# Expert stage of a hybrid backbone step: every second weighted row summed on TensorE with diagonals, routing steps spread anew over VectorE

## The chip, the cores and the metric

The kernel is written in Bass and runs as one program on one NeuronCore of a Trainium2 chip. The metric is the device time of one execution in microseconds, median of several runs. The engines named below are TensorE (PE, with PEld for its weight loads), VectorE (DVE), ScalarE (ACT), GpSimd (POOL) and SyncE (SP), and 16 transfer engines (DMA) between memory (HBM) and the on-chip SBUF. TensorE writes to PSUM.

## What is computed

One inference step of a backbone of two layers over 128 context tokens and 512 latent tokens with 1024 channels. Each layer has four token mixers, a merge, and then a retrieval of experts by product keys. The change is in this last part. For each token and each of 8 heads, 16 experts out of 16384 are chosen; each chosen expert has a row in the table u and one in the table v, of 1024 float32 each:

```python
def block(xb):
    qh = (xb @ wq).reshape(t, PEER_HEADS, 2, half)
    s = jnp.einsum('thpd,hpnd->thpn', qh, keys)
    sv, si = lax.top_k(s, PEER_TOPK)
    cand = (sv[:, :, 0, :, None] + sv[:, :, 1, None, :]).reshape(t, PEER_HEADS, -1)
    best, pos = lax.top_k(cand, PEER_TOPK)
    e = jnp.take_along_axis(cidx, pos, -1)
    g = jax.nn.softmax(best, -1)
    act = jax.nn.gelu(jnp.einsum('thkd,td->thk', u_tab[e], xb))
    return jnp.einsum('thk,thkd->td', g * act, v_tab[e])
```

The result is scaled by a gate, added to ALPHA times the residual and layer-normalised.

## The kernel before, in words

Tokens lie on the 128 partitions; 640 tokens are five tiles. `build` runs the layers in a hardware loop, and in each, after the mixers, the merge and the query projection, `route_stage` chooses the experts of tile 0. Then `expert_stage` runs five times: the first tile, a loop over the three middle ones, and the last.

**Rows and slots.** A token has PICKS = 128 picks. Row n of a tile is, for every token at once, pick n of u (n < 128) or pick n - 128 of v: a gather of 128 rows of 4 KB, 512 KB, into one of SLOTS = 16 slots. Gathers are issued one by one by GpSimd (`gather`, L603, the operation at L605), each after the row 16 before it was used (the semaphore `s_used`, L613). The first 16 rows of the next tile are issued at the end of this one (L615 to L619), after the route has written its indices (`route.s.idx`), so each later tile finds them in place. `s_rows` counts what has landed.

**Scoring phase.** VectorE makes h from x, shift and scale (L641, L642) when all small loads are there (L640), then takes the 128 rows of u in turn: one fused multiply and sum for each (L654), which gives one score per token. A few short operations with a Tanh on ScalarE (L658 to L664) turn the scores into the weights `wt`.

**Summing phase.** VectorE takes the 128 rows of v in turn and adds each, times its weight per token, to one of two accumulators (L675, `sums[:, n % 2]`; the first two by L672). Then the two are added (L681), and gate, residual and norm follow (L682 to L684, `norm_steps`). SyncE stores the tile. All engines meet at a barrier between tiles.

**Routing of the next tile.** `Route.vector` is a generator that `expert_stage` steps on VectorE between rows: 16 searches for the best 16 of 128 scores (`top16`, L475), one sum of candidates (L488), 8 searches among 256, a step of small operations, and six steps on 128x2048 elements (compare, multiply, reduce, twice, L508 to L513), and the indices and the softmax. That makes 34 calls. Up to now one call stands at every sixth row (L649 and L666):

```python
if n >= SLOTS and n % 6 == 2:
    next(portions, None)
```

So 18 portions lie in the scoring phase, the others in the summing phase until they are used up. TensorE transposes the queries and multiplies them with the keys at the start of a tile (`Route.tensor`), ScalarE copies the results (`read_scores`) and later computes the exponentials (`exponentials`, L464). The last tile of a layer routes nothing.

## Time and profile before

| | |
|---|---|
| median of 3 runs | 11505.73 us |
| lowest, highest | 11464.73, 11508.0 us |
| span of the profiled execution | 11569.3 us |
| VectorE busy in it | 6635.5 us, 57% |
| TensorE busy | 4979.2 us, 43% |
| GpSimd busy | 4844.4 us, 42% |
| read from HBM, written | 1835.90 MB, 151.36 MB |

The span is that of one execution under the profiler, from its first to its last instruction; no other time was recorded for this execution, and the span lies 0.55% above the median of the runs. Busy times count instructions, not waits. In the trace each instruction has a line of the program, and idle time in front of it is given with what ended it. A gather's busy time on POOL is the writing of its descriptors, not the transfer.

### The profile page before, as it was taken

Reading aid. Unit: us, or ns where it says so; the run is one execution under the profiler, and the core shown is the slowest. Engines: PE = TensorE matmul, PEld = TensorE weight load, DVE = VectorE, ACT = ScalarE, POOL = GpSimd, SP = SyncE. Lnnn points to the kernel's source line nnn. Section 1 sums busy time; section 2 is a strip of 40 time slices with the busy share of each in tenths; the row PEclk is TensorE's granted clock in tenths of the full one; section 3 lists DMA queues with packets and bytes.
Section 4 is the critical chain, followed back from the end, with each engine's and each line's share of the span. In section 5 each row is a group of like instructions: output and inputs, shape, how many; then the busy total and the mean of one; then the engine's idle time right before and its main releaser. Section 6 shows DMA issues by size and latency. Waiting matters only on the chain. (4 is left out here: it accounts for less than half of the span.)

```text
span 11569.3 us, 78677 instructions
## 1 busy us (share of the span) xinstructions
PE 4979.2 (43%) x26538; PEld 4019.4 (35%) x26538; DVE 6635.5 (57%) x8797; ACT 1285.8 (11%) x1948; POOL 4844.4 (42%) x3168
## 2 busy tenths in 40 slices
PE   6998354358684000000069983553586740000000
PEld 3886354348633000000038763443586330000000
DVE  3332534542235988988933325345422459889888
ACT  0002222221110000000000022222221100000000
POOL 1320424422102776776713204244231027767766
PEclk8995677667787555555589956776687875555555
DMA  4320211220132999998943302102202239999989
GB/s 156 126 104 27 86 53 33 82 85 27 66 126 93 341 328 331 338 325 329 374 154 120 106 31 80 58 29 86 81 27 100 93 130 323 330 332 342 329 325 359
DMA packets 627902, 1985.29 MB, mean 172 GB/s; under 512 B 73397, under 2 KB 97845, under 8 KB 620729
## 3 DMA queue, kind: packets, MB, share of 16 engines
q0 software_dynamic: 368640, 1342.34, 31.6%
q1 hardware_dynamic: 258922, 638.85, 15.3%
q8 instruction: 160, 2.62, 0.1%
q14 instruction: 180, 1.47, 0.0%
HBM read 1835.90 MB, written 151.36 MB: 172 GB/s over the span
## 5 line engine op out<-in xcount | busy, mean ns | idle before, releaser
L605 POOL DMA_INDIRECT experts_row<-in_peer_u,expert_idx x1152 | 1502.8, 1305 | 863.3 <-issue 346.7
L654 DVE CUSTOM_DVE_ANT_0 expert_junk<-experts_row,expert_h 128x1024 f32<-128x1024 f32 x1280 | 1519.1, 1224 | 127.8 <-DMA experts_row<-in_peer_u,expert_idx 85.5
L675 DVE SCALAR_TENSOR_TENSOR expert_sums<-experts_row,expert_wt,expert_sums 128x1024 f32<-128x1024 f32 x1260 | 1565.1, 1305 | 29.8 <-remote 10.8
L605 POOL DMA_INDIRECT experts_row<-in_peer_v,expert_idx x1280 | 1359.8, 1062 | 485.2 <-issue 372.3
L334 POOL TENSOR_TENSOR proj_wl<-proj_w,proj_wh 128x4096 fp32r<-128x4096 f32 (+1 forms) x56 | 499.6, 8921 | 2227.1 <-DVE proj_wh L382 2227.1
L444 PE MATMUL expert_pt<-expert_ident,expert_q 128*128 128x128 f32 x128 | 29.2, 422 | 2680.6 <-DMA expert_iota<-in_iota 2680.6
L444 PEld LDWEIGHTS expert_pt<-expert_ident,expert_q 128*128 128x128 f32 x128 | 26.1, 226 | 2682.2 <-DMA expert_iota<-in_iota 2682.2
L311 PE MATMUL proj_ps<-proj_wl,proj_hT 128*128 128x512 f32 (+1 forms) x2240 | 882.6, 394 | 97.3 <-POOL proj_wl L334 97.3
L311 PE MATMUL proj_ps<-proj_wh,proj_hT 128*128 128x512 f32 (+1 forms) x2240 | 881.7, 394 | 0.0
L311 PE MATMUL proj_ps<-proj_wh,proj_hTl 128*128 128x512 f32 (+1 forms) x2240 | 881.1, 393 | 0.0
L187 PE MATMUL mod_ps<-mod_w,mod_c_in 128*2 128x512 f32 x384 | 173.9, 611 | 834.1 <-DMA mod_w<-in_w_mod 834.1
L324 DVE COPY proj_o<-proj_ps 128x512 f32<-128x512 f32 (+1 forms) x112 | 76.8, 686 | 750.7 <-PE proj_ps L311 750.7
L311 PEld LDWEIGHTS proj_ps<-proj_wl,proj_hT 128*128 128x128 f32 x2240 | 422.9, 189 | 197.4 <-issue 98.8
L311 PEld LDWEIGHTS proj_ps<-proj_wh,proj_hT 128*128 128x128 f32 x2240 | 422.9, 189 | 98.7
L311 PEld LDWEIGHTS proj_ps<-proj_wh,proj_hTl 128*128 128x128 f32 x2240 | 422.8, 189 | 98.8
L2122 POOL TENSOR_TENSOR rw_lev<-rw_nm,rres_levels 128x1024 f32<-128x1024 f32 x140 | 357.0, 2566 | 198.2 <-PE rw_ps L2036 178.4
L378 DVE SCALAR_TENSOR_TENSOR proj_dist<-proj_w 128x2048 f32<-128x2048 f32 (+1 forms) x112 | 288.3, 2574 | 241.3 <-PE proj_ps L311 238.9
L1444 POOL TENSOR_TENSOR gdn_lev<-gdn_a,gres_levels 128x512 f32<-128x512 f32 x140 | 214.9, 1549 | 495.2 <-DVE gdn_a L1477 432.7
L1626 POOL TENSOR_TENSOR hg_kl<-hg_kT,hg_ex 128x1024 f32<-128x1024 f32 x70 | 194.4, 2782 | 516.9 <-ACT hg_ex L1664 516.5
L187 PEld LDWEIGHTS mod_ps<-mod_w,mod_c_in 128*2 128x2 f32 x384 | 31.8, 86 | 974.4 <-issue 946.0
L2156 DVE TENSOR_TENSOR rw_invT<-rw_invT,rw_ps 128x512 f32<-128x512 f32 x120 | 82.6, 688 | 492.7 <-PE rw_ps L2045 492.7
L2112 POOL TENSOR_TENSOR rw_kd<-rw_x,rw_dec 128x1024 f32<-128x1024 f32 x10 | 23.6, 2364 | 776.0 <-ACT rw_emid L2085 776.0
(486 smaller groups left out, 11775.5 us busy)
## 6 DMA issues: line engine op xcount, KB each, us to landing
proj_w<-in_w_in SPq DMA_DIRECT2D x46, 2048.0 KB, 9.8
mod_w<-in_w_mod SPq DMA_DIRECT2D x24, 2048.0 KB, 7.8
scratch_PR<-proj_o SPq DMA_DIRECT2D x46, 1024.0 KB, 5.3
rprep_xs<-scratch_PR SPq DMA_DIRECT2D x30, 928.0 KB, 13.7
gprep_xs<-scratch_PR SPq DMA_DIRECT2D x30, 768.0 KB, 7.8
scratch_RQ<-rprep_res SPq DMA_DIRECT2D x10, 2304.0 KB, 7.2
merge_gates<-scratch_PR SPq DMA_DIRECT2D x10, 2048.0 KB, 7.3
experts_row<-in_peer_v,expert_idx POOLq DMA_INDIRECT x1280
```

Source lines behind the costliest of these rows:

```text
L187: mm = pe.matmul(ps[0:2, j % 2, :], c_in[:, k, :], w[:, j % 2, k, :], start=(k == 0), stop=(k == KD - 1))
L311: mm = pe.matmul(ps[:, m, 0:width], ours[:, k, m * P:(m + 1) * P], theirs[:, b, k, 0:width], start=(k == 0 and n_product == 0), stop=(k == ...
L324: copy(o[:, b, m, 0:width], ps[:, m, 0:width]).then_inc(s, 1)
L334: pool.tensor_tensor(w_low[:, b, :, cols], w[:, b, :, cols], w_high[:, b, :, cols], ALU.subtract).then_inc(s_low, 1)
L378: dve.scalar_tensor_tensor(out=dist[:, :, cols], in0=w[:, b, blocks, cols], scalar=4097.0, in1=w[:, b, blocks, cols], op0=ALU.mult, op1=AL ...
L605: pool.indirect_dma_start(out=row[:, n % SLOTS, :], out_offset=None, in_=e.peer_u if n < PICKS else e.peer_v, in_offset=bass.IndirectOffse ...
L654: dve.tensor_tensor_reduce(junk[:, n % 2], row[:, n % SLOTS, :], h[:], 1.0, 0.0, ALU.mult, ALU.add, hid[:, n:n + 1]).then_inc(s_used, 1)
L675: ins = dve.scalar_tensor_tensor(out=acc, in0=row[:, n % SLOTS, :], scalar=wt[:, k:k + 1], in1=acc, op0=ALU.mult, op1=ALU.add)
L1444: pool.tensor_tensor(of_dir(lev[:, v % 2], d), of_dir(a, d), over4(r.levels[:, v, d, :]), ALU.mult).then_inc(sd[d].lev, 1)
L1626: pool.tensor_tensor(kl[:, v % 2], kT[:], ex[:, v % 2], ALU.mult).then_inc(s.kl, 1)
L2122: pool.tensor_tensor(of_dir(lev[:, v % 2], d), of_dir(nm, d), over8(r.levels[:, v, d, :]), ALU.mult).then_inc(sd[d].lev, 1)
L2156: dve.tensor_tensor(part, part, change, ALU.add).then_inc(sd[d].xt, 1)
```

## The change

In the summing phase VectorE accumulates only the even picks, in two accumulators as before. For each odd pick k, ScalarE builds a 128x128 diagonal matrix from the identity (`eye`, a new load) times `wt[:, k]` in one of four buffers; TensorE multiplies it with the row, in two halves of 512 columns, and sums over all 64 odd picks in PSUM (`acc`). VectorE adds `acc` at the end (one operation more). GpSimd's wait for a free slot asks the semaphore of the engine that uses the row (`row_free`). In PSUM, the route's two tiles shrink from four banks to two each, and its transposes and products go through them in four groups. The routing portions are spread anew: 9 in the scoring phase (one for each 12 rows), 25 over the 64 even rows of the summing phase. The exponentials on ScalarE go between the diagonals, before that of pick 87.

```diff
-        self.pt, self.ps = st.ps("pt", [P, 4, CHUNK]), st.ps("ps", [P, 4, CHUNK])
+        self.pt, self.ps = st.ps("pt", [P, 2, CHUNK]), st.ps("ps", [P, 2, CHUNK])
...
+        for g in range(4):
+            if g >= 2:
+                pe.wait_ge(s.q, g - 1)
+            for c in range(4):
+                t = pe.transpose(self.pt[:, g % 2, c * P:(c + 1) * P], self.q[:, 4 * g + c, :], self.ident[:])
+            t.then_inc(s.t, 1)
+        for g in range(4):
+            pe.wait_ge(s.q, g + 1)
+            if g >= 2:
+                pe.wait_ge(s.sc, g - 1)
+            for c in range(4):
+                b = 4 * g + c
+                mm = pe.matmul(self.ps[:, g % 2, c * P:(c + 1) * P], self.qT[:, b, :], self.keys[:, b, :],
+                               start=True, stop=True)
+            mm.then_inc(s.mm, 1)
...
+PORTIONS = 34
+BEST_PORTION = 25
+EARLY = 9
+DIAGS = 4
+
+
+def later_portions(k):
+
+    return (PORTIONS - EARLY) * (k + 2) // PICKS
...
+        eye, diag = st.sb("eye", [P, P]), st.sb("diag", [P, DIAGS, P])
+        acc = st.ps("acc", [P, 2, CHUNK])
...
+        def row_free(eng, n):
+            k = n - PICKS
+            if k >= 0 and k % 2:
+                eng.wait_ge(s_mmused, k // 2 + 1)
+            else:
+                eng.wait_ge(s_used, n + 1 if k < 0 else PICKS + k // 2 + 1)
+
+        def arrived(eng, n):
+            eng.wait_ge(s_rows[n % SLOTS], turn * (16 * per_tile) + 16 * (n // SLOTS + 1))
...
+                ld(eye[:], e.ident)
...
-                        pool.wait_ge(s_used, n - SLOTS + 1)
+                        row_free(pool, n - SLOTS)
...
-                        pool.wait_ge(s_used, 2 * PICKS - SLOTS + n + 1)
+                        row_free(pool, 2 * PICKS - SLOTS + n)
...
+            @block.tensor
+            def _(pe):
+                if route_next:
                     route.tensor(pe)
+                for k in range(1, PICKS, 2):
+                    pe.wait_ge(s_diag, k // 2 + 1)
+                    arrived(pe, PICKS + k)
+                    for half in range(2):
+                        mm = pe.matmul(acc[:, half, :], diag[:, k // 2 % DIAGS, :],
+                                       row[:, (PICKS + k) % SLOTS, half * CHUNK:(half + 1) * CHUNK],
+                                       start=(k == 1), stop=(k == PICKS - 1))
+                    mm.then_inc(s_mmused, 1)
...
+                act.wait_ge(s_in, 16 * 8)
...
-                if route_next:
-                    route.exponentials(act)
+                act.wait_ge(s_wt, 1)
+                emitted = False
+                for k in range(1, PICKS, 2):
+                    if route_next and not emitted and EARLY + later_portions(k - 1) > BEST_PORTION:
+                        route.exponentials(act)
+                        emitted = True
+                    if k // 2 >= DIAGS:
+                        act.wait_ge(s_mmused, k // 2 + 1 - DIAGS)
+                    act.activation(diag[:, k // 2 % DIAGS, :], eye[:], ACT.Copy, scale=wt[:, k:k + 1])                       .then_inc(s_diag, 1)
...
-                dve.wait_ge(s_in, 16 * 7)
+                dve.wait_ge(s_in, 16 * 8)
...
-                    if n >= SLOTS and n % 6 == 2:
+                    if n >= SLOTS and (n - SLOTS) % 12 == 6:
...
-                step(dve.tensor_tensor(wt[:], wt[:], th[:], ALU.mult))
-                for n in range(PICKS, 2 * PICKS):
-                    if n % 6 == 2:
+                dve.tensor_tensor(wt[:], wt[:], th[:], ALU.mult).then_inc(s_wt, 1)
+                dve.wait_ge(s_wt, 1)
+                for k in range(0, PICKS, 2):
+                    n, j = PICKS + k, k // 2
+                    for _ in range(later_portions(k) - (later_portions(k - 2) if k else 0)):
                         next(portions, None)
-                    arrived(n)
-                    k = n - PICKS
-                    acc = sums[:, n % 2, :]
-                    if k < 2:
-                        ins = dve.tensor_scalar(acc, row[:, n % SLOTS, :], wt[:, k:k + 1], None, ALU.mult)
+                    arrived(dve, n)
+                    part = sums[:, j % 2, :]
+                    if j < 2:
+                        ins = dve.tensor_scalar(part, row[:, n % SLOTS, :], wt[:, k:k + 1], None, ALU.mult)
                     else:
-                        dve.wait_ge(s_used, n - 1)
-                        ins = dve.scalar_tensor_tensor(out=acc, in0=row[:, n % SLOTS, :], scalar=wt[:, k:k + 1],
-                                                       in1=acc, op0=ALU.mult, op1=ALU.add)
+                        dve.wait_ge(s_used, PICKS + j - 1)
+                        ins = dve.scalar_tensor_tensor(out=part, in0=row[:, n % SLOTS, :], scalar=wt[:, k:k + 1],
+                                                       in1=part, op0=ALU.mult, op1=ALU.add)
                     ins.then_inc(s_used, 1)
                 assert next(portions, None) is None
-                dve.wait_ge(s_used, 2 * PICKS)
-                acc = sums[:, 0, :]
-                step(dve.tensor_tensor(acc, acc, sums[:, 1, :], ALU.add))
-                step(dve.tensor_tensor(acc, acc, gate[:], ALU.mult))
-                step(dve.scalar_tensor_tensor(out=acc, in0=x[:], scalar=ALPHA, in1=acc, op0=ALU.mult, op1=ALU.add))
-                norm_steps(dve, step, s_var, s_std, acc, stats, mv, gamma, beta).then_inc(s_x, 1)
+                dve.wait_ge(s_used, PICKS + PICKS // 2)
+                out = sums[:, 0, :]
+                step(dve.tensor_tensor(out, out, sums[:, 1, :], ALU.add))
+                dve.wait_ge(s_mmused, PICKS // 2)
+                step(dve.tensor_tensor(out, out, acc[:].rearrange("p a b -> p (a b)"), ALU.add))
+                step(dve.tensor_tensor(out, out, gate[:], ALU.mult))
+                step(dve.scalar_tensor_tensor(out=out, in0=x[:], scalar=ALPHA, in1=out, op0=ALU.mult, op1=ALU.add))
+                norm_steps(dve, step, s_var, s_std, out, stats, mv, gamma, beta).then_inc(s_x, 1)
```

VectorE, start of the summing phase of a middle tile, before (`expert_cand` are the candidates of the next tile's route, `expert_best` its choice, `expert_sums` the two accumulators):

```order
L672 TENSOR_SCALAR expert_sums<-experts_row,expert_wt 128x1024 x2
L675 SCALAR_TENSOR_TENSOR expert_sums<-experts_row,expert_wt,expert_sums 128x1024 x4
L476 MAX expert_best<-expert_cand 128x8
L477 MAX_INDEX expert_pos<-expert_best,expert_cand 128x8
L478 MATCH_REPLACE expert_cleft<-expert_best,expert_cand 128x256
L479 MAX expert_best<-expert_cleft 128x8
L480 MAX_INDEX expert_pos<-expert_best,expert_cleft 128x8
L675 SCALAR_TENSOR_TENSOR expert_sums<-experts_row,expert_wt,expert_sums 128x1024 x6
```

And now (`expert_sc` are the next tile's scores, since the route is less far here):

```order
L717 TENSOR_SCALAR expert_sums<-experts_row,expert_wt 128x1024 x2
L481 MAX expert_sv<-expert_sc 128x8
L482 MAX_INDEX expert_si<-expert_sv,expert_sc 128x8
L483 MATCH_REPLACE expert_left<-expert_sv,expert_sc 128x128
L484 MAX expert_sv<-expert_left 128x8
L485 MAX_INDEX expert_si<-expert_sv,expert_left 128x8
L720 SCALAR_TENSOR_TENSOR expert_sums<-experts_row,expert_wt,expert_sums 128x1024 x3
L481 MAX expert_sv<-expert_sc 128x8
```

Six accumulations stood between two portions; now there are two or three, and each stands for two picks.

ScalarE, one middle tile from its first to its last operation, before:

```order
L459 COPY expert_qT<-expert_pt 128x512 x4
L462 COPY expert_sc<-expert_ps 128x512 x4
L631 ACTIVATE expert_th<-expert_cub 128x128
L467 ACTIVATE expert_ex<-expert_best 128x128
L635 ACT_TABLE_LOAD
L635 ACTIVATE expert_mv<-expert_mv 128x1
```

And now:

```order
L464 COPY expert_qT<-expert_pt 128x512 x4
L467 COPY expert_sc<-expert_ps 128x512 x4
L671 ACTIVATE expert_th<-expert_cub 128x128
L680 ACTIVATE expert_diag<-expert_eye,expert_wt 128x128 x43
L472 ACTIVATE expert_ex<-expert_best 128x128
L680 ACTIVATE expert_diag<-expert_eye,expert_wt 128x128 x21
L682 ACT_TABLE_LOAD
L682 ACTIVATE expert_mv<-expert_mv 128x1
```

The 64 diagonals stand between the Tanh and the square root of the norm, 43 of them ahead of the exponentials.

## Rows read from the trace of the kernel before

**Rows 1.** Page, parts 1 and 2: busy time, clock and DMA in 40 slices

```profile
PE 4979.2 (43%) x26538; PEld 4019.4 (35%) x26538; DVE 6635.5 (57%) x8797; ACT 1285.8 (11%) x1948; POOL 4844.4 (42%) x3168
...
DMA  4320211220132999998943302102202239999989
```

**Rows 2.** Stretches, scoring phase of the eight routing tiles, busy by engine

```profile
core 0: us, PE busy (x) PEld busy (x) DVE busy (x) ACT busy (x) POOL busy (x), PEclk, DMA share, GB/s
...
sum 1573.90, PE 61.66 PEld 59.95 DVE 1471.51 ACT 45.03 POOL 1252.76; mean PE 7.71 PEld 7.49 DVE 183.94 ACT 5.63 POOL 156.60
```

**Rows 3.** Stretches, summing phase of the same eight tiles

```profile
4354.80:4564.70 209.90, 0.00 (x0) 0.00 (x0) 199.23 (x218) 2.10 (x4) 147.64 (x141) 0.50 0.95 357
...
sum 1668.70, PE 0.00 PEld 0.00 DVE 1593.90 ACT 16.84 POOL 1176.36; mean PE 0.00 PEld 0.00 DVE 199.24 ACT 2.10 POOL 147.04
```

**Rows 4.** Stretches, both phases of the two tiles without routing

```profile
5428.10:5608.80 180.70, 0.00 (x0) 0.00 (x0) 158.12 (x258) 0.00 (x0) 140.65 (x117) 0.50 0.91 331
5608.80:5790.50 181.70, 0.00 (x0) 0.00 (x0) 172.32 (x145) 1.80 (x3) 127.93 (x124) 0.50 0.94 364
11190.20:11381.80 191.60, 0.00 (x0) 0.00 (x0) 157.28 (x258) 0.00 (x0) 148.48 (x121) 0.50 0.90 325
11381.80:11553.00 171.20, 0.00 (x0) 0.00 (x0) 169.09 (x145) 1.79 (x3) 114.69 (x120) 0.50 0.94 371
```

**Rows 5.** Timeline, scoring: start us, us, engine, line, operation

```profile
4198.99 1.22 DVE L654 CUSTOM_DVE_ANT_0 expert_junk<-experts_row,expert_h 128x1024 f32<-128x1024 f32 x1
...
4200.19 1.99 POOL L605 DMA_INDIRECT experts_row<-in_peer_u,expert_idx  x1 [0.30 <-issue]
...
4202.48 0.94 POOL L605 DMA_INDIRECT experts_row<-in_peer_u,expert_idx  x1 [0.30 <-issue]
```

**Rows 6.** Timeline, summing with a routing step

```profile
4460.79 2.27 DVE L513 TENSOR_REDUCE expert_ids<-expert_hot 128x128 f32<-128x2048 f32 x1
4462.10 0.94 POOL L605 DMA_INDIRECT experts_row<-in_peer_v,expert_idx  x1 [0.30 <-issue]
...
4470.36 2.28 DVE L508 TENSOR_TENSOR expert_hot<-expert_partf,expert_iota 128x2048 f32<-128x2048 f32 x1
4470.42 3.03 POOL L605 DMA_INDIRECT experts_row<-in_peer_v,expert_idx  x1 [0.30 <-issue]
```

**Rows 7.** Groups of one summing phase: busy us, mean ns, idle before

```profile
L675 DVE SCALAR_TENSOR_TENSOR expert_sums<-experts_row,expert_wt,expert_sums 128x1024 f32<-128x1024 f32 x126 | 155.9, 1307 | 3.1 <-remote 2.3 <-DVE expert_pos L480 0.2 <-DVE expert_hot L508 0.2
L605 POOL DMA_INDIRECT experts_row<-in_peer_v,expert_idx x123 | 130.8, 1064 | 49.8 <-issue 34.8 <-DVE expert_sums L675 14.9
```

**Rows 8.** Group of the same in a tile without routing

```profile
L605 POOL DMA_INDIRECT experts_row<-in_peer_v,expert_idx x58 | 63.2, 1089 | 17.7 <-issue 17.7
```

**Rows 9.** Timeline, TensorE at the full clock, merge stage

```profile
3329.50 13.04 PE L779 MATMUL merge_ps<-merge_wb,merge_yT 128*128 128x512 f32 x30
```

**Rows 10.** Timeline, a weight load between the first matmuls of the kernel

```profile
32.49 0.13 PEld L187 LDWEIGHTS mod_ps<-mod_w,mod_c_in 128*2 128x2 f32 x1 [0.72 <-issue]
```

**Rows 11.** Stretches of three other stages: busy TensorE and its granted clock

```profile
37.00:92.00 55.00, 51.06 (x119) 9.52 (x117) 4.75 (x7) 0.00 (x0) 0.00 (x0) 1.00 0.73 257
920.00:1120.00 200.00, 176.59 (x552) 124.91 (x552) 57.56 (x117) 52.49 (x118) 0.00 (x0) 0.50 0.01 4
1855.00:1899.00 44.00, 29.34 (x237) 26.95 (x235) 27.44 (x16) 10.33 (x13) 33.01 (x12) 1.00 0.00 1
```

**Rows 12.** Timeline, end of a tile

```profile
5773.24 0.97 POOL L605 DMA_INDIRECT experts_row<-in_peer_v,expert_idx  x1 [0.30 <-issue]
5781.04 1.22 DVE L681 TENSOR_TENSOR expert_sums<-expert_sums 128x1024 f32<-128x1024 f32 x1
...
5789.24 1.22 DVE L560 TENSOR_TENSOR expert_sums<-expert_sums,expert_beta 128x1024 f32<-128x1024 f32 x1
```

**Rows 13.** Timeline, from one tile to the next

```profile
4141.73 0.33 SPq L598 DMA_DIRECT2D scratch_X<-expert_sums  x1
4146.62 0.35 SPq L586 DMA_DIRECT2D expert_idx<-scratch_EIDX  x1
```

32 lines of the change are left out of this document (9 added, 23 removed).

## The prediction

> **What bounds the kernel now.** I read the page's busy times first, then stretches by phase, then waits and timelines inside a phase. No engine is the bound of the whole: VectorE is busy for 57% of the span, and the transfer engines are full only in the two expert sections, slices 14 to 20 and 34 to 40 [rows 1]. The change touches nothing but these, so the sum is made there, tile by tile. A layer has five tiles; four of them also route the next tile. A tile is a **scoring phase** (rows 0 to 127 of peer_u, each a dot product on VectorE) and a **summing phase** (rows 128 to 255 of peer_v, each an accumulation on VectorE).
>
> Scoring takes 1573.9 / 8 = 196.7 us in a routing tile, with VectorE busy 183.9 [rows 2]. Summing takes 1668.7 / 8 = 208.6 us, with VectorE busy 199.2: 95% [rows 3]. In the two tiles without routing the phases take 180.7 and 181.7, and 191.6 and 171.2 [rows 4]. So VectorE is nearly full while it sums. But GpSimd, which issues each gather, is close behind. A gather that nothing disturbs is 0.94 us and 0.30 us of issue, 1.24 us [rows 5]. While the dot products run back to back it takes 1.99 us, and the next starts 2.29 us after it, the time of two dot products. So in scoring, GpSimd is held up by VectorE and VectorE then waits for rows: without routing it is busy for only 158 of the 181 and 192 us [rows 4]. It is a pair, not one engine.
>
> In summing this hold is weak, except where a routing step with two large inputs runs: the gather beside the 128x2048 multiply or compare takes 3.03 us, the one beside the reduction of the same size 0.94 [rows 6]. Over one summing phase GpSimd's gathers cost 1.064 + 34.8 / 123 = 1.35 us each, and it waits another 14.9 us in total for VectorE to free a slot [rows 7]. That is the proof that VectorE is the bound there, and also how small the room below it is: 125 gathers of the tile are still to be issued when the phase begins (141 counted in the stretch, less the 16 of the next tile), and at 1.35 us these alone are 168 of the 208.6 us.
>
> **The change, step by step.**
>
> *Summing on VectorE.* 64 of the 128 accumulations go, each 1.307 us [rows 7]: 84 us less. Nine of 18 routing portions come over from scoring. A portion costs (183.9 - 157.7) / 18 = 1.5 us by the difference of the busy times [rows 2, 4], so 13 us more. VectorE would need 199.2 - 84 + 13 = 128 us. It stops being the bound, and what is late next is the supply of rows.
>
> *Supply of rows.* What a gather will cost is shown by no row, since no stretch has accumulations on every second row. Below, it is GpSimd's own 1.24 us. Above, it is the stretch where VectorE accumulated without pause and GpSimd was waiting for nothing: (63.2 + 17.7) / 58 = 1.40 us [rows 8]. The transfers give a third figure: 371 GB/s at a share of 0.94 [rows 4] is 395 GB/s at a full share, and 512 KB are then 1.33 us. I take 1.33 us, near the middle of the two and at the transfers' own figure; both ends go into the range. So 125 x 1.33 = 166.3 us. The four large routing steps add 3.03 - 0.94 = 2.09 us each [rows 6]. Before, 16 buffered rows hid this; now GpSimd has no such lead, so 8.4 us are on the path.
>
> The Trainium skill (GPSIMD Engine Reference, Key points) says that GpSimd shares its SBUF interfaces with VectorE and contends with its instructions that have two SBUF inputs. For the large multiply the trace agrees (3.03 us). For the accumulation, which also has two such inputs, it agrees only by some 0.1 us, since a gather beside it averages 1.06 us. By that rule half the accumulations gone would bring a gather to 1.24 us, and the sum below would be 11250 us.
>
> *TensorE.* Each odd row takes two matmuls of 512 columns, that is four records with weight loads. At the full clock, 2.4 GHz, 30 such records take 13.04 us [rows 9], so a row takes 1.74 us, and one comes every 2 x 1.33 = 2.66 us. At 1.2 GHz a record's pitch is 0.13 + 0.72 = 0.85 us [rows 10] and a row takes 3.40 us, more than 2.66. Which level is granted is the main doubt. In the modulation stage TensorE began at the low pitch and then ran 55 us at 1.00; a stage that kept it busy for 29.3 of 44 us (67%) held 1.00 as well, but the attention stage held 0.50 at 88% busy, with narrow matmuls [rows 11]. The new work is 512 columns wide and 1.74 / 2.66 = 65% busy, like the second of these. I take the full clock. TensorE is then beside the transfers, and only its last row counts.
>
> *ScalarE.* 64 diagonals of 128x128, four ahead. ScalarE was busy 2.1 of 209 us there [rows 3], so I cost them at nothing: even 1 us each would fit under 2.66 us. Its wait for the exponentials comes before the diagonal of row 87, where VectorE, no longer late, has done that step already.
>
> *End of the phase.* The last gather ends at 5774.2 and the last accumulation starts at 5781.0 - 1.3 = 5779.7, so landing is 5.6 us; from there the old tail, first addition included, is 5790.5 - 5781.0 = 9.4 us [rows 12]. In the new tail the addition of the two halves hides beside TensorE's last row and the addition from PSUM takes its place. Phase: 166.3 + 8.4 + 5.6 + 1.7 + 9.4 = 191.4 us, against 208.6: **17.2 us less**.
>
> *Scoring.* Nine portions fewer. VectorE would save 13 us, but it waits for GpSimd anyway. The tiles without any routing are 16.0 and 5.1 us shorter [rows 2, 4], half of their mean is **5.3 us less**; 0 and 8 are the ends.
>
> *Between tiles.* The next tile's 16 gathers used to be issued while VectorE drained its buffer. Now they start when the last peer_v gather is out: 16 x 1.24 = 19.8 us, landed 5.6 later, at 25.4. The tail, and 4.9 us from the store to the next stage's first load [rows 13], end at 5.6 + 1.7 + 9.4 + 4.9 = 21.6 us. So the gathers take the queues from the loads that VectorE waits for during 3.8 us: **3.8 us more**, between 0 and 8. The route index, now ready only near row 122, could delay the first of them by about a microsecond; it is in that range. The extra load of the identity and the route's smaller PSUM (four groups pass through two banks) are in the first 20 us, before the first portion asks for scores: nothing.
>
> *Sum.* Routing tile: -17.2 - 5.3 + 3.8 = -18.7 us, times 8 is -149.6. Tiles without routing: 124 x 1.33 + 16.7 = 181.6 (was 181.7) and 120 x 1.33 + 16.7 = 176.3 (was 171.2), +5.0. Together -144.6 us, which is 1.25% of the profiled span of 11569.3. That span lies 0.55% above the median of the runs, 11505.7 us, so I take the share of the median: **11362 us**.
>
> **The rivals.** About 0.5% (58 us) is what a measurement of this kernel can tell from no change.
>
> *TensorE stays at 1.2 GHz* (the slower side). 64 x 3.40 = 217.6, with 9.4 of tail and 1.5 for the first row, 228.5 us a phase: +19.9 - 5.3 = +14.6 for eight tiles and +46.8, +57.3 for the others, +221 in all, so 11725 us. It decides once the mean cost of an odd row passes 2.66 us, that is a mean clock under 0.65. For it speaks attention's 0.50 at 88%; against it the other two stages [rows 11], and that a TensorE which fell behind would be fully busy. Chance 0.06. The Trainium skill (TensorE: Matmul & The Clock Gate, HAM oscillation) describes matmuls that wait for a transfer before every tile and fall back to the half clock each time. This change has that form, and by that rule the time is this rival's; the 67% stage speaks against it.
>
> *GpSimd is not freed.* Gathers stay at 1.40 us (+8.8), scoring gains nothing (+5.3), the gap costs 8 (+4.2): a routing tile is then 0.4 us shorter than before, and the two others together 22 longer: 11525 us. The 1.99 us of scoring speaks for it, the low density of accumulations against it. Chance 0.18 that it goes over half of this way, which is above 11448.
>
> *GpSimd is wholly freed.* 1.24 us a gather (-11.3), 8 in scoring (-2.7), no cost between tiles (-3.8): -36.5 x 8 - 17 = -309 us, so 11198. Chance 0.12 for under 11230.
>
> **How the numbers follow.** The forecast has 0.60; 0.04 is left to what I have not seen, half of it on either side. Faster by over 0.5% (under 11448) is 0.60 + 0.12 + 0.02 = 0.74, the unfreed GpSimd 0.18 is about the same, and slower is 0.06 + 0.02 = 0.08. The range leaves out TensorE at the half clock and the outermost part of either GpSimd case: 11215 to 11510.
>
> **What would show it.** In the changed profile: the summing phase near 191 us, VectorE busy near 130 of it; GpSimd waiting for no slot, its gathers at 1.33 us with issue; granted clock 1.00 in summing, and a TensorE row at 1.74 us; scoring near 191 us; some 4 us more between tiles. It would be wrong if the clock stayed at 0.50 in summing, if gathers cost 1.40 or 1.24, or if a wait for diagonals or for TensorE's slots showed up on GpSimd.

## The result, and the profile after

| | us |
|---|---|
| before, median of 5 runs (lowest, highest) | 11493.54 (11464.73, 11508.0) |
| after, median of 5 runs (lowest, highest) | 11574.33 (11552.47, 11597.5) |
| after / before | 1.0070, 95% interval 1.0051 to 1.0089 |
| span of the profiled execution, after | 11572.5 |

The change makes the kernel **slower by 0.7%**, 81 us. The forecast was 11362 us. The profiled execution's own time is 11574.33 us, 1.8 us above its span.

The page of the changed kernel, its busy line and four of its groups, answers to [rows 1, 7]:

```profile
PE 6264.0 (54%) x29098; PEld 4483.5 (39%) x29098; DVE 5886.1 (51%) x8167; ACT 1536.7 (13%) x2588; POOL 4971.2 (43%) x3168
...
L660 PE MATMUL expert_acc<-experts_row,expert_diag 128*128 128x512 f32 x2560 | 1284.1, 628 | 2464.6 <-ACT expert_diag L680 1815.4
...
L636 POOL DMA_INDIRECT experts_row<-in_peer_v,expert_idx x1280 | 1435.6, 1122 | 390.3 <-issue 335.1
...
L720 DVE SCALAR_TENSOR_TENSOR expert_sums<-experts_row,expert_wt,expert_sums 128x1024 f32<-128x1024 f32 x620 | 796.3, 1285 | 579.2 <-DMA experts_row<-in_peer_v,expert_idx 550.1
...
L680 ACT ACTIVATE expert_diag<-expert_eye,expert_wt 128x128 f32<-128x128 f32 x640 | 251.8, 400 | 1383.6 <-PE expert_acc L660 1376.7
```

VectorE lost 749 us of work, as meant, and now waits 550 us for rows. TensorE and ScalarE wait most of the time too. GpSimd alone waits for little but its own issue (335 of the 390 us ahead of its peer_v gathers), so the supply of rows is the bound, as forecast.

The stretches, in the columns of [rows 2]: the scoring phase of the eight routing tiles (sum), one summing phase and the sum of the eight, and the sum of the gaps between tiles:

```profile
sum 1581.80, PE 62.86 PEld 58.19 DVE 1358.30 ACT 37.38 POOL 1269.59; mean PE 7.86 PEld 7.27 DVE 169.79 ACT 4.67 POOL 158.70
```

```profile
3909.00:4105.10 196.10, 129.65 (x256) 44.89 (x256) 139.69 (x220) 27.14 (x68) 154.62 (x137) 0.95 0.97 363
...
sum 1567.90, PE 1031.20 PEld 360.88 DVE 1117.59 ACT 224.87 POOL 1235.53; mean PE 128.90 PEld 45.11 DVE 139.70 ACT 28.11 POOL 154.44
```

```profile
sum 241.00, PE 0.00 PEld 0.00 DVE 0.19 ACT 0.00 POOL 33.67; mean PE 0.00 PEld 0.00 DVE 0.02 ACT 0.00 POOL 4.21
```

Summing fell from 208.6 us [rows 3] to 1567.9 / 8 = 196.0. Scoring went from 196.7 [rows 2] to 197.7, although VectorE has 14 us less to do in it. The gap between a tile's last operation and the next tile's first rose from 17.9 us (by the same stretches before) to 241.0 / 8 = 30.1, and now GpSimd works in it. With the tiles without routing (below, 725.2 us in all by [rows 4], now 735.7) the expert sections cost 15 us more by these two traces; the medians differ by 81. Most of the missing part is in the trace of before, as e1 shows.

The two tiles without routing answer to [rows 4]:

```profile
5413.50:5597.70 184.20, 0.00 (x0) 0.00 (x0) 158.14 (x258) 0.00 (x0) 144.13 (x117) 0.50 0.90 323
5597.70:5788.10 190.40, 126.07 (x256) 44.28 (x256) 92.67 (x82) 28.46 (x68) 137.00 (x124) 0.97 0.93 349
11195.60:11378.00 182.40, 0.00 (x0) 0.00 (x0) 158.17 (x259) 0.00 (x0) 142.26 (x117) 0.50 0.91 327
11378.00:11556.70 178.70, 126.82 (x256) 44.69 (x256) 92.61 (x82) 28.45 (x68) 122.89 (x124) 0.96 0.94 371
```

**The gap.** The timeline at the end of a tile, after (start us, us, engine, line, operation). It answers to [rows 13]:

```profile
4531.31 1.22 DVE L565 TENSOR_TENSOR expert_sums<-expert_sums,expert_beta 128x1024 f32<-128x1024 f32 x1
...
4532.67 0.33 SPq L629 DMA_DIRECT2D scratch_X<-expert_sums  x1
...
4537.37 0.94 POOL L636 DMA_INDIRECT experts_row<-in_peer_u,expert_ridx  x1 [0.30 <-issue]
4550.47 0.35 SPq L616 DMA_DIRECT2D expert_idx<-scratch_EIDX  x1
...
4563.64 1.22 DVE L688 TENSOR_TENSOR expert_h<-expert_x,expert_scale 128x1024 f32<-128x1024 f32 x1 [31.11 <-DMA expert_eye<-in_ident]
```

The last of the 16 gathers for the next tile ends at 4538.3, 5.8 us after the tile is done. The next stage's first load follows 12.2 us after that gather and 17.8 us after the store; before it was 4.9 us after the store. The trace has one more record there, which the views leave out: GpSimd's drain at the end of the block, which ends at 4547.6, 9.3 us after its last gather. SyncE's wait for the store is over at 4539.3; all engines leave the barrier only at 4547.8, and the next stage starts behind that.

### The profile page after: what moved, and what is told of

Read it like the earlier page. It is cut to its first block and busy times, and to the rows that moved or that the text cites. A ratio compares the mean times of both kernels' runs of the same rounds, so it can differ in the third digit from the quotient of the medians.

```text
span 11572.5 us, 83895 instructions
## 1 busy us (share of the span) xinstructions
PE 6264.0 (54%) x29098; PEld 4483.5 (39%) x29098; DVE 5886.1 (51%) x8167; ACT 1536.7 (13%) x2588; POOL 4971.2 (43%) x3168
## 3 DMA queue, kind: packets, MB, share of 16 engines
q14 instruction: 172, 1.41, 0.0%
## 5 line engine op out<-in xcount | busy, mean ns | idle before, releaser
L660 PE MATMUL expert_acc<-experts_row,expert_diag 128*128 128x512 f32 x2560 | 1284.1, 628 | 2464.6 <-ACT expert_diag L680 1815.4
L636 POOL DMA_INDIRECT experts_row<-in_peer_u,expert_idx x1152 | 1534.9, 1332 | 852.7 <-issue 347.5
L660 PEld LDWEIGHTS expert_acc<-experts_row,expert_diag 128*128 128x128 f32 x2560 | 449.9, 195 | 3293.7 <-issue 2157.8
L636 POOL DMA_INDIRECT experts_row<-in_peer_v,expert_idx x1280 | 1435.6, 1122 | 390.3 <-issue 335.1
L720 DVE SCALAR_TENSOR_TENSOR expert_sums<-experts_row,expert_wt,expert_sums 128x1024 f32<-128x1024 f32 x620 | 796.3, 1285 | 579.2 <-DMA experts_row<-in_peer_v,expert_idx 550.1
L680 ACT ACTIVATE expert_diag<-expert_eye,expert_wt 128x128 f32<-128x128 f32 x640 | 251.8, 400 | 1383.6 <-PE expert_acc L660 1376.7
L1673 POOL TENSOR_TENSOR hg_kl<-hg_kT,hg_ex 128x1024 f32<-128x1024 f32 x70 | 195.3, 2796 | 516.9 <-ACT hg_ex L1711 516.5
L324 ACT COPY proj_o<-proj_ps 128x512 f32<-128x512 f32 (+1 forms) x168 | 97.8, 582 | 1945.5 <-PE proj_ps L311 1945.5
```

Source lines behind the costliest of these rows:

```text
L324: copy(o[:, b, m, 0:width], ps[:, m, 0:width]).then_inc(s, 1)
L636: pool.indirect_dma_start(out=row[:, n % SLOTS, :], out_offset=None, in_=e.peer_u if n < PICKS else e.peer_v, in_offset=bass.IndirectOffse ...
L660: mm = pe.matmul(acc[:, half, :], diag[:, k // 2 % DIAGS, :], row[:, (PICKS + k) % SLOTS, half * CHUNK:(half + 1) * CHUNK], start=(k == 1) ...
L680: act.activation(diag[:, k // 2 % DIAGS, :], eye[:], ACT.Copy, scale=wt[:, k:k + 1]) .then_inc(s_diag, 1)
L720: ins = dve.scalar_tensor_tensor(out=part, in0=row[:, n % SLOTS, :], scalar=wt[:, k:k + 1], in1=part, op0=ALU.mult, op1=ALU.add)
L1673: pool.tensor_tensor(kl[:, v % 2], kT[:], ex[:, v % 2], ALU.mult).then_inc(s.kl, 1)
```

## The experiments

All on the phases of the eight routing tiles; each mean is from the stretches of the kernel's own trace. "Gather" is the pace of the peer_v gathers, busy time and issue and waits together. The time is a median; the ratio is to the kernel before, run on the same chip (11498.64 us with e1 to e4, 11488.21 with e5 to e8, 11506.51 with e9 to e12).

| | time | ratio, 95% interval | scoring | summing | gap | gather |
|---|---|---|---|---|---|---|
| before, first trace | 11493.54 | | 196.7 | 208.6 | 17.9 | 1.46 |
| after | 11574.33 | 1.0070 (1.0051, 1.0089) | 197.7 | 196.0 | 30.1 | 1.44 |
| e1 before again | 11501.14 | 0.9996 (0.9983, 1.0009) | 196.4 | 202.2 | 17.9 | 1.41 |
| e2 prefetch 8 | 11521.26 | 1.0017 (1.0004, 1.0030) | 197.1 | 195.3 | 24.7 | 1.44 |
| e3 even sums cut | 11413.48 | 0.9927 (0.9898, 0.9956) | 194.2 | 180.2 | 28.1 | 1.31 |
| e4 portions only | 11735.98 | 1.0207 (1.0187, 1.0227) | 197.2 | 218.8 | 27.3 | 1.52 |
| e5 portions back | 11508.84 | 1.0012 (0.9998, 1.0027) | 195.4 | 194.2 | 29.4 | 1.43 |
| e6 one dot at a time | 11593.26 | 1.0089 (1.0063, 1.0115) | 209.8 | 201.5 | 17.9 | 1.53 |
| e7 first loads | 11462.88 | 0.9975 (0.9957, 0.9993) | 197.6 | 202.2 | 13.9 | 1.41 |
| e8 all mended | 11385.85 | 0.9914 (0.9885, 0.9943) | 197.7 | 190.8 | 14.2 | 1.40 |
| e9 before, mended | 11456.01 | 0.9962 (0.9946, 0.9979) | 197.9 | 201.7 | 14.1 | 1.41 |
| e10 after, first loads | 11521.16 | 1.0011 (0.9994, 1.0028) | 199.7 | 197.4 | 25.1 | 1.45 |
| e11 e8, portions late | 11445.98 | 0.9940 (0.9920, 0.9960) | 198.2 | 198.3 | 14.2 | 1.46 |
| e12 before, prefetch 8 | 11547.53 | 1.0037 (1.0019, 1.0055) | 195.2 | 201.7 | 23.0 | 1.41 |

**e1: the kernel before, unchanged.**

> The kernel before, unchanged, for a second profile of it, since its first profiled span (11569 us) lay above all its timed runs and the changed kernel's did not. Theory A (the expert section of before varies from run to run, and the first profile caught a long one): span near 11490 us, the expert phases together some 70 us shorter than 4111 us. Rival (the variation lies elsewhere): expert phases at 4111 us again and the difference in other stages. Time: ratio 1.000.

The time is that of before. Its span, 11526.8 us, is that of the slowest of its ten runs and not the 11490 expected; its expert sections take 4052.7 us, 58 less than in the first trace (70 were expected), and the stages around them 16 more. The stretches of its summing phases (one, and the sum of the eight) and the sum of its gaps:

```profile
3925.50:4127.60 202.10, 0.00 (x0) 0.00 (x0) 199.16 (x218) 2.10 (x4) 147.49 (x141) 0.50 0.97 371
...
sum 1617.70, PE 0.00 PEld 0.00 DVE 1594.02 ACT 16.83 POOL 1170.80; mean PE 0.00 PEld 0.00 DVE 199.25 ACT 2.10 POOL 146.35
```

```profile
sum 143.10, PE 0.00 PEld 0.00 DVE 0.30 ACT 2.57 POOL 0.00; mean PE 0.00 PEld 0.00 DVE 0.04 ACT 0.32 POOL 0.00
```

VectorE's busy time is the same to 0.01 us (199.25, and 199.24 in [rows 3]), but the phase takes 202.2 us, not 208.6. The four later traces that keep this phase as it was (e6, e7, e9, e12) have 201.5 to 202.2. So the first trace was the odd one: 6.4 us of idle VectorE in each of eight phases, 51 us in all. Against e1 the change does this: summing -6.2, scoring +1.3 to 1.4, gap +12.2 us, times 8 is +59 of the 81 us measured. That is the account the other runs test.

The two tiles without routing are 735.7 - 721.1 = +14.6 us, together +74, but that part is not shown to be the change's. In the six traces in which VectorE sums all rows (before, e1, e4, e7, e9, e12; e6 is left aside, since its scoring is altered) these tiles take 704.5 to 737.9 us, 721.6 on average; in the six with the full work of the change (after, e2, e5, e8, e10, e11) 702.9 to 735.7, 717.9 on average. The stages outside the expert sections, which no edit touches, vary as well, from 7440 to 7493 us, and are 28 us shorter in the changed trace than in e1's. So where the last 22 us of the 81 lie is open.

**e2: 8 rows fetched ahead instead of 16, in the changed kernel.**

```diff
-                for n in range(0 if first else SLOTS, 2 * PICKS):
+                for n in range(0 if first else 8, 2 * PICKS):
...
-                    for n in range(SLOTS):
+                    for n in range(8):
```

> The changed kernel, but only 8 of the next tile's 16 rows are gathered at a tile's end; the other 8 are the first gathers of the next tile. Theory A (the time between tiles, 30.1 us instead of 17.9, is GpSimd's: the barrier waits for its drain, 9.5 us after its last gather, and the last gather now comes late): 8 x 1.24 = 9.9 us less between tiles, 20 us, so 8 x 9.9 = 79 us less than the changed kernel, 11495 us, if the 8 early gathers do not delay the loads. Rival (the loads wait in the transfer queues behind gathers, as forecast): the same bytes are still queued, now in the very time of the loads, so 28 to 32 us between tiles and a time within 20 us of the changed kernel's.

It gives 53 us of the 81 back, where theory A had 79. Its timeline at the end of a tile:

```profile
4125.07 0.95 POOL L636 DMA_INDIRECT experts_row<-in_peer_u,expert_ridx  x1 [0.30 <-issue]
4129.68 1.23 DVE L565 TENSOR_TENSOR expert_sums<-expert_sums,expert_beta 128x1024 f32<-128x1024 f32 x1
4130.98 0.33 SPq L629 DMA_DIRECT2D scratch_X<-expert_sums  x1
4136.07 0.35 SPq L616 DMA_DIRECT2D expert_idx<-scratch_EIDX  x1
...
4156.19 1.23 DVE L688 TENSOR_TENSOR expert_h<-expert_x,expert_scale 128x1024 f32<-128x1024 f32 x1 [25.29 <-DMA expert_eye<-in_ident]
```

The last gather ends 4.9 us before the tile does, and the next stage's first load is 5.1 us after the store again. But the loads now take 20.1 us until VectorE starts, against 13.2 in the changed kernel (4563.64 - 4550.47), since the 8 gathers left for the new stage go out beside them (e12 shows the same in the kernel before). That is what theory A had left out.

**e3: the even sums cut.** The changed kernel, with each even accumulation from the third on done for 64 of its 1024 channels; it leaves out most of the even half of the sum.

```diff
-                        ins = dve.scalar_tensor_tensor(out=part, in0=row[:, n % SLOTS, :], ...
-                                                       in1=part, op0=ALU.mult, op1=ALU.add)
+                        ins = dve.scalar_tensor_tensor(out=part[:, 0:64], in0=row[:, n % SLOTS, 0:64], ...
+                                                       in1=part[:, 0:64], op0=ALU.mult, op1=ALU.add)
```

> The changed kernel with VectorE's accumulation of the even picks cut to 64 of 1024 columns (from the third even pick on), so most of the even half of the sum is left out. It tells what a gather costs when VectorE leaves GpSimd alone in summing. Theory A (an accumulation holds the port that GpSimd's descriptor writing needs, 1.28 us at a time, and out of step with it costs 0.1 to 0.2 us a gather): gathers at 1.25 to 1.29 us, summing phase 196 less 125 x 0.13 = 180 us. Rival (the transfers, not GpSimd, set 1.40 us): gathers stay at 1.38 to 1.43 us and the phase at 194 to 197 us.

Groups of one summing phase (busy us, mean ns, idle before), first of the changed kernel, then of e3, then a stretch of e3:

```profile
L636 POOL DMA_INDIRECT experts_row<-in_peer_v,expert_idx x124 | 141.9, 1144 | 37.8 <-issue 35.4 <-PE expert_acc L660 2.4
...
L720 DVE SCALAR_TENSOR_TENSOR expert_sums<-experts_row,expert_wt,expert_sums 128x1024 f32<-128x1024 f32 x62 | 79.6, 1285 | 50.4 <-DMA experts_row<-in_peer_v,expert_idx 46.6 <-DVE expert_si L485 1.5 <-DVE expert_ids L518 0.7
```

```profile
L636 POOL DMA_INDIRECT experts_row<-in_peer_v,expert_idx x125 | 125.6, 1005 | 38.1 <-issue 30.2 <-PE expert_acc L660 5.8 <-DVE expert_sums L720 2.1
...
L720 DVE SCALAR_TENSOR_TENSOR expert_sums<-experts_row,expert_wt,expert_sums 128x64 f32<-128x64 f32 x62 | 17.6, 284 | 96.5 <-DMA experts_row<-in_peer_v,expert_idx 89.9 <-DVE expert_si L485 4.0 <-issue 1.2
```

```profile
3908.70:4087.50 178.80, 126.79 (x256) 44.33 (x256) 77.86 (x220) 27.14 (x68) 137.31 (x137) 0.97 1.01 400
```

VectorE was waiting for rows already, so its 62 us less cannot act through its own queue. Still the phase falls by 15.8 us, because the gathers get faster: 1144 to 1005 ns. Theory A held, with a gather at 1.31 us. The half of the accumulations that the change left still slows GpSimd. It also shows that TensorE, with the same 127 us, was not the bound.

**e4: the portions alone**, spread as in the change, in the kernel before: all accumulations stay on VectorE.

```diff
-                    if n >= SLOTS and n % 6 == 2:
+                    if n >= SLOTS and (n - SLOTS) % 12 == 6:
...
-                    if n % 6 == 2:
+                    for _ in range(25 * (n - PICKS + 1) // PICKS - 25 * (n - PICKS) // PICKS):
                         next(portions, None)
```

> The kernel before with only the routing portions spread as in the change (9 in scoring, 25 over summing), VectorE still sums all rows. Theory A (scoring is paced by GpSimd, so nine portions fewer give nothing there, and VectorE bounds summing): scoring 196 to 198 us, summing 208.6 + 13 = 222 us, 8 x 13 = 104 us slower than before, ratio 1.009. Rival (scoring gains the forecast 5.3 us): 8 x 8 = 62 us slower, ratio 1.005.

This is the dear part without its counterweight: +237 us, more than either expectation had, 214 of them in the routing tiles by the traces. Summing takes 16.6 us more a tile, of which 213.2 - 199.2 = 14.0 are VectorE's extra work; scoring gains nothing (+0.8) though it lost that work, as theory A said; and the gap, which neither had, grows by 9.4 us, since the route's indices come 17.5 us before the tile's end instead of 65, and the 16 gathers that need them move with them:

```profile
L605 POOL DMA_INDIRECT experts_row<-in_peer_u,expert_ridx x14 | 14.1, 1007 | 17.0 <-DVE expert_ridx L516 13.1 <-issue 4.0
```

**e5: the portions back**, in the changed kernel: 18 in scoring, as before.

```diff
-EARLY = 9
+EARLY = 18
...
-                    if n >= SLOTS and (n - SLOTS) % 12 == 6:
+                    if n >= SLOTS and n % 6 == 2:
```

> The changed kernel with the routing portions where they were: 18 in scoring (one for each six rows), 16 over summing. Theory A (scoring is paced by GpSimd's gathers, which VectorE's dot products hold up, and the portions run in VectorE's waits): scoring stays at 197 us with twice the portions; in summing nine portions fewer change nothing by their own time, since VectorE has 56 us of slack there, and the gap stays at 30 us because GpSimd, not the index, was late: within 0.2% of the changed kernel, 11555 to 11590 us. Rival (each portion costs in scoring what was forecast, 5.3 us for nine): scoring 203 us, 42 us slower, 11615 us. Second rival (the late portions hold up the gathers at the end of summing, which cost 1.55 us each there): summing 4 to 8 us shorter, 30 to 60 us faster than the changed kernel.

66 us faster than the changed kernel by the medians, 40 us in the expert sections of the traces (4126.4 to 4086.3 us). No expectation held as it stood: theory A had no change, and the second rival had the time but put it in a summing phase 4 to 8 us shorter, where 1.8 are measured. The trace is that of the slowest of eleven runs (11580.98 us), so where the other 26 us lie is open. Scoring takes the 14 us of VectorE work back and gets no longer (195.4, 197.7 before this edit). The gap hardly moves (29.4): the indices are there 26 us before the end, but GpSimd's own last peer_v gather now ends only 17 us before it, and the 16 gathers follow that.

**e6: one dot product at a time**, in the kernel before: each waits for the one just ahead of it instead of the one before that.

```diff
-                    if n >= 2:
-                        dve.wait_ge(s_used, n - 1)
+                    if n >= 1:
+                        dve.wait_ge(s_used, n)
```

> The kernel before, but in scoring VectorE waits for the dot product just before instead of the one before that, so that its pitch goes from 1.145 us to about 1.3 us; no work is left out. Theory A (a gather of 1.24 us does not fit between the starts of two dot products 1.145 us apart, so that it takes two, 2.29 us; with a pitch above 1.24 us one gather fits to each): a slower VectorE makes scoring faster, gathers near 1.35 us instead of 1.62, scoring 180 to 190 us instead of 196, 60 to 160 us faster in all, ratio 0.986 to 0.995. Rival (VectorE's time is what counts): 128 x 0.15 = 19 us more in each scoring phase less its 12 us of waits, 70 to 190 us slower.

Slower by 0.9%, 105 us, in scoring alone (209.8 us); the rival held. The group of the gathers there, e6 and then e1:

```profile
L605 POOL DMA_INDIRECT experts_row<-in_peer_u,expert_idx x112 | 131.7, 1176 | 78.9 <-DVE expert_hid L654 50.0 <-issue 28.9
```

```profile
L605 POOL DMA_INDIRECT experts_row<-in_peer_u,expert_idx x112 | 150.6, 1345 | 63.6 <-issue 33.8 <-DVE expert_hid L654 29.7
```

The gathers are 170 ns shorter, and VectorE waits for no row any more; but in the timeline each dot product now starts 1.38 us after the one before it (4205.08, 4206.46, 4207.83), where two took 2.29 us [rows 5]. So spacing the dot products does relieve GpSimd, and costs VectorE more than that. As a remedy it failed.

**e7: the tile's first loads apart**, in the kernel before. x, scale and shift get a semaphore of their own, so that VectorE's first operation waits for three loads instead of seven.

```diff
-                ld = Loads(sp, s_in)
+                ld = Loads(sp, s_first)
                 ld(x[:], rows(e.X, i * P))
...
-                dve.wait_ge(s_in, 16 * 7)
+                dve.wait_ge(s_first, 16 * 3)
```

> The kernel before, but VectorE starts a tile when x, scale and shift are there and waits for the other four loads only before the weights. Theory A (of the 17.9 us between tiles 12.6 pass from the first load to VectorE's start, half of it for loads that nobody needs yet): 5 to 6 us less between tiles, and since scoring is paced by GpSimd from its first freed slot on, all of it is gained: 8 x 5.5 + 2 x 5.5 = 55 us, ratio 0.995. Rival (scoring gives it back, since the gathers then compete with the late loads): ratio 0.998 to 1.000.

The gap falls by 4.0 us, which is 32 us for eight; scoring takes 1.2 us more, 10 us for eight; the medians differ by 25. That lies between the theory (55 us) and its rival.

**e8: e2, e5 and e7 together**, on the changed kernel.

> The changed kernel with the portions where they were, 8 of the 16 rows gathered at the next tile's start, and VectorE's start after three loads. Theory A (the change lost its gain between tiles): the gap falls from 30.1 us to 15 to 18, summing stays at 195 us; 8 x 13 + 2 x 5 = 115 us less than the changed kernel, 11460 us, ratio to before 0.996. Rival (the gap of 24.7 us with split gathers is the transfers' and stays): ratio 1.001, as with split gathers alone.

The fastest kernel of the study: **0.9914** of before, and 188 us below the change as it was made. The gap is 14.2 us, summing 190.8. The groups of one summing phase show who is waited for: GpSimd 5.8 us for TensorE's slots, the rest its own.

```profile
L639 POOL DMA_INDIRECT experts_row<-in_peer_v,expert_idx x124 | 136.5, 1101 | 37.8 <-issue 32.0 <-PE expert_acc L663 5.8
```

**e9: the mendings without the change** (e2's and e7's edits on the kernel before).

> The kernel before with the two mendings of e8 that it can take: 8 rows fetched ahead instead of 16, and the tile's first three loads on a semaphore of their own. Theory (the change pays once the gap is mended): the summing phase stays at 202 us and the gap at 14 to 16 us, so about 11440 to 11480 us, and e8 (11386) stays ahead by over 0.5%. Rival (the mendings alone made e8's gain): this kernel comes within 0.3% of 11386 us.

The gap is mended just as well (14.1), summing stays at 201.7. e8 is ahead of it by 0.48% in ratio, just under what the theory asked, with intervals that do not meet; the medians differ by 70 us. The expert sections of the traces differ by 110 us (3936.8 and 4046.9), 87 of them in summing and 23 in the tiles without routing, which vary that much by themselves. e9 is also hardly ahead of e7 alone (0.9962 and 0.9975): with the first loads apart the shorter prefetch costs nothing and brings nothing in the kernel before. So the transfer of work to TensorE does pay, by some 11 us a summing phase, once nothing behind it is late.

**e10: the changed kernel with the first loads apart, and nothing else.**

> The changed kernel, only with the first loads on a semaphore of their own; 16 rows are still fetched ahead. Theory (the gap is GpSimd's drain after its late gathers): the next stage still starts 17 to 18 us after the tile's end, since nothing in it is earlier, and only the loads after it get 3 to 4 us shorter: about 11545 us, gap near 26 us. Rival (the gap is the loads competing with the late gathers): the gap falls by 8 us or more, to under 11510 us.

The next stage starts where it did, and only the loads after it are shorter:

```profile
4126.98 0.93 POOL L639 DMA_INDIRECT experts_row<-in_peer_u,expert_ridx  x1 [0.31 <-issue]
4139.59 0.35 SPq L617 DMA_DIRECT2D expert_idx<-scratch_EIDX  x1
...
4147.35 1.23 DVE L691 TENSOR_TENSOR expert_h<-expert_x,expert_scale 128x1024 f32<-128x1024 f32 x1 [23.98 <-DMA expert_shift<-scratch_MOD]
```

From the last gather's end (4127.9) to the first load are 11.7 us again, and from there 7.8 us to VectorE instead of 13.2. The gap accounts for 5.0 x 8 = 40 us, but scoring (+2.0) and summing (+1.4) take 27 of them back in this trace, and the tiles without routing, with their spread, are 27 us shorter; the median fell by 53, under the theory's 11545. The rival, a gap shorter by 8 us or more, did not come.

**e11: e8 with the portions late again.**

> e8 without its return of the routing portions: the changed kernel (EARLY 9) with 8 rows fetched ahead and the first loads apart. Theory (drain and loads are most of the gain): gap 14 to 16 us, summing phase 195 us, 11420 to 11450 us. Rival (the late portions are the main cost of the change): 11490 us or more, since e2 stood at 11521.

11446 us, as the drain and the loads alone would have it, though summing takes 198.3 us and not 195. The portions are the last 0.26% of e8 (the two intervals overlap; summing is 7.5 us longer here). It is only 10 us below e9, which is not told apart from nothing: with the portions late, TensorE's help is nearly used up.

**e12: 8 rows fetched ahead in the kernel before.**

> The kernel before, only with 8 rows fetched ahead instead of 16. There GpSimd's drain ends 1.9 us after the tile's end and the store 2.9 us after it. Theory: the drain is not the last of the two, so the next stage still starts 5 to 6 us after the end; the 8 gathers that are now issued beside the tile's first loads make the first dot product 3 to 7 us later: 11520 to 11550 us, slower by 0.3 to 0.5%. Rival (less fetched ahead is good by itself, as in the changed kernel, 53 us): 11450 us.

Slower by 0.4%, 41 us, as the theory had it:

```profile
4116.75 0.93 POOL L605 DMA_INDIRECT experts_row<-in_peer_u,expert_ridx  x1 [0.31 <-issue]
4133.43 1.22 DVE L560 TENSOR_TENSOR expert_sums<-expert_sums,expert_beta 128x1024 f32<-128x1024 f32 x1
4134.73 0.33 SPq L598 DMA_DIRECT2D scratch_X<-expert_sums  x1
4139.64 0.35 SPq L586 DMA_DIRECT2D expert_idx<-scratch_EIDX  x1
...
4156.79 1.22 DVE L641 TENSOR_TENSOR expert_h<-expert_x,expert_scale 128x1024 f32<-128x1024 f32 x1 [22.14 <-DMA expert_g<-scratch_G]
```

GpSimd is done 17 us before the tile's end, and the next stage still starts 4.9 us after the store [rows 13]: with the drain out of the way, the store decides. The same edit that was worth 53 us in the changed kernel costs 41 here, because here nothing was late and the 8 gathers only get in the way of the loads.

## Why the prediction was wrong

It said 144.6 us less in the trace; against e1's trace of before the expert sections take 74 more. The difference of 218 us is in four steps. Steps 1 and 3 had the mechanism wrong, step 2 the baseline and the price of a gather, and step 4 is within the spread.

1. **"Between tiles: 3.8 us more".** Measured +12.2, so 8 x 8.4 = 67 us. I had the late gathers right (5.8 us after the end, and the old one 7.3 before it), but priced only their competition with the loads, and took the 4.9 us from store to first load as fixed [rows 13]. In before two ends were nearly level there: the store, waited for until 2.7 us after the tile's end, and a drain of GpSimd that ends 2.3 us after it, 9.6 us behind the last gather. Moving the gathers by 13 us, past the tile's end, made the drain last. e2, e10 and e12 show it from three sides. The rule "name what is late next" was applied to the transfers, and not to the engine that issues them.

2. **"Phase: 191.4 us, 17.2 less".** Measured 196.0, and 6.2 less than a typical 202.2: 8 x 11.0 = 88 us. Of these 51 us are the baseline: I noticed that the profiled execution was 0.55% over the median, and spread that excess over the whole span by taking the share; but it lay mostly in the phase being changed. VectorE was busy for 199.2 of 208.6 us and waited for no transfer [rows 3, 7]; nothing in these rows explains the other 9.4 us, and that was the sign. What made it idle in that execution is open. The other 37 us are the supply of rows: 125 x 1.44 = 180.0 us, with everything in it, where I had 166.3 + 8.4 = 174.7. The plain gather was sized too low and the large routing steps too high: they were priced at 2.09 us each, but beside them a gather now mostly takes 1.90 us, not 3.03:

```profile
4469.22 1.28 DVE L720 SCALAR_TENSOR_TENSOR expert_sums<-experts_row,expert_wt,expert_sums 128x1024 f32<-128x1024 f32 x1 [0.72 <-DMA experts_row<-in_peer_v,expert_idx]
4469.62 1.70 POOL L636 DMA_INDIRECT experts_row<-in_peer_v,expert_idx  x1 [0.31 <-issue]
4470.42 2.29 DVE L516 TENSOR_TENSOR expert_hot<-expert_hot,expert_sif 128x2048 f32<-128x2048 f32 x1
4471.62 1.90 POOL L636 DMA_INDIRECT experts_row<-in_peer_v,expert_idx  x1 [0.30 <-issue]
```

VectorE's busy time was too low as well, 128 us against 139.7: its accumulations overlap at their ends, so that 126 of them fill 155.9 us [rows 7], and with 64 fewer they still fill 79.6. That cost nothing, since VectorE was no longer the bound. The rest held: from the last peer_v gather to the tile's end 16.7 us were forecast, and 16.4 to 18.2 are measured; ScalarE's diagonals take 0.40 us each and delay nobody. The page puts most of TensorE's waits down to them (1815.4 us), but in the three phases looked at (two routing tiles and one without) every diagonal after the first is ready at least 1.6 us before its matmul starts, mostly 8: the wait is for rows.

3. **"Scoring: 5.3 us less".** Measured +1.3, 53 us, of which 42 are the gain that did not come; the other 10 are no more than the spread between traces (195.2 to 197.9 in those of before, e1, e7, e9 and e12). I inferred the gain from the tiles without routing, which need no routing work at all. But scoring is bound by gathers that the dot products hold up, and a portion is, as I read it, a pause in which they are not held up. e4, and e5 in reverse, show that 14 us of VectorE's work there are free in both directions. The prediction itself called scoring "a pair, not one engine", and then took half the gain all the same.

4. **"Tiles without routing: +5.0"**: +14.6 against e1, 10 us. The spread of these tiles, 33 us between traces with the work of before, is larger than that, so nothing is shown here.

Of the rivals the one that came nearest is "GpSimd is not freed" (11525 us): a gather at 1.40 us and no gain in scoring are about what was measured. In the trace that it was worked out from it stands for 19 us more in the expert sections, and the changed trace has 15 more. That is partly luck: its summing phase is 8.4 us shorter where 12.6 are measured, and its gap 8 us longer where 12.2 are. The 49 us by which its time falls short come mostly from the baseline, as in step 2.

**TensorE's clock**, the doubt that held the slower side, was a small matter: the granted clock was 0.94 to 0.96 in the summing phases, and TensorE took 1.96 us a row instead of 1.74, although the clock was at 1.00 there; GpSimd waited 2.4 us for it in the phase shown under e3. It was not 1.00, as forecast. Each phase begins at 0.50, the level of 1.2 GHz, and in seven of the eight the clock falls back to 0.50 once or twice for a few microseconds. Ahead of one such fall TensorE had waited 1.12, 1.27 and 1.91 us for three rows on end; the last of these rows, and a stretch of it in the columns of [rows 2]:

```profile
4477.74 3.42 PE L660 MATMUL expert_acc<-experts_row,expert_diag 128*128 128x512 f32 x4 [1.91 <-DMA experts_row<-in_peer_v,expert_idx]
```

```profile
4478.10:4481.50 3.40, 3.06 (x4) 0.68 (x2) 1.82 (x2) 0.30 (x1) 2.79 (x3) 0.50 0.89 281
```

The Trainium skill (TensorE: Matmul & The Clock Gate, HAM oscillation) led me to that rival. The trace agrees with the fall it describes for matmuls that wait for transfers, but for single rows only, ten times in eight phases, and not before every row. The row of 3.42 us also confirms the rival's price of 3.40, which its own source did not show: the stretch around [rows 10] has a granted clock of 1.00.

The Trainium skill (GPSIMD Engine Reference, Key points) also says that GpSimd contends with VectorE's instructions of two SBUF inputs, and e3 agrees: taking most of 62 accumulations away made the gather 139 ns shorter. I had read from [rows 7] that this contention is worth 0.1 us and took the upper middle of the range; the accumulations in the new order hold each gather more than the old ones did.

There a mechanism was missed, too, and the traces show it. In before, six accumulations in a row take 7.54 us, 1.24 each, the very pace of an undisturbed gather, and each gather starts right behind the start of one:

```profile
4368.00 7.54 DVE L675 SCALAR_TENSOR_TENSOR expert_sums<-experts_row,expert_wt,expert_sums 128x1024 f32<-128x1024 f32 x6
4368.06 0.94 POOL L605 DMA_INDIRECT experts_row<-in_peer_v,expert_idx  x1 [0.30 <-issue]
4369.30 0.94 POOL L605 DMA_INDIRECT experts_row<-in_peer_v,expert_idx  x1 [0.30 <-issue]
```

Of the 988 peer_v gathers recorded in the eight summing phases 659 start at most 0.08 us after an accumulation's start, and they take 0.94 or 0.95 us. In the changed kernel, of 991, it is 11. There 236 start more than 0.1 us into an accumulation, with 0.3 us or more of it left, and every one of them ends 0.81 or 0.82 us after the accumulation's end, as the gather of 1.70 us under step 2 does (71 such in before). They take 1.52 us on average, so the holding costs (1.52 - 0.94) x 236 / 8 = 17 us a phase, against 6 in before by the same count. So the two engines have fallen out of step: with half the accumulations left fewer gathers meet one, but most of those that do meet it in its middle. This is counted in the traces; no run set the step itself.

## What to carry to other kernels

Work moved off the engine that binds only pays down to the next bound, so price the next bound with the work still on it, and follow it to the end of the stage: an engine that now finishes last brings its own closing costs (here a drain of 9 us ahead of the next stage) onto the path. Before using a profiled execution as a baseline, compare the phase to be changed with its engine's busy time; an excess over the median may all lie there. And judge an edit such as a shorter prefetch by what is late in that kernel: the same one gave 53 us in one and cost 41 in the other.

## What the hardware showed unasked

- GpSimd's drain at the end of a block ends long after its last indirect gather: 8.7 to 10.1 us at the ends of the routing tiles of before, after and e4, 6.7 to 8.1 us in e2 and e8, and the next stage starts behind it. Where that gather ends 17 us ahead of the tile (e12), it takes 8.6 to 9.6 us and costs nothing. What the drain waits for was not tried.
- A gather that starts in the middle of a 128x1024 accumulation on VectorE ends 0.81 us after that accumulation, in all 236 cases of the changed trace; one that starts at most 0.08 us after its start takes 0.93 to 0.95 us, as if alone, in all 670 cases of the traces of before and after.
- The share of the transfer engines is no measure of what is left: 0.97 at 363 GB/s in the changed kernel, and 1.01 at 400 GB/s in e3, in the same phase. My figure of 1.33 us a gather came from such a share (0.94 at 371 [rows 4]).
- TensorE was granted 0.94 to 0.96 of its full clock over each summing phase while it was busy for two thirds of it, in bursts of 1.96 us: 1.00 for most of the phase, 0.50 at its two ends and in short falls between.
